# The gating unit's in-projection as seven products of two by two blocks

## The diff under test

Two chunks of weights are taken as a pair, and their product with all tokens is split into two by two blocks (halves of the contraction, halves of the tokens, the two chunks). Seven products of half-size operands, with sums of the blocks formed beforehand on VectorE, replace the eight; each product covers two blocks of 128 tokens and four k steps, in one bank. VectorE combines the seven into four quarters, which it writes into zs, and ScalarE applies GELU there, in place (the first product is copied to SBUF by ScalarE). The sums of the next pair's weights are formed during a pair, and those of the first pair and of the tokens at the end of the stage before. The gate rows move into the third pair; the mixing products move into the fourth, and their biases for half of the columns are added by ScalarE. Two products of the first pair are computed ahead. The core of the diff:

```diff
             def turn(m):
-                pe.wait_ge(s["srcT_ready"], NX * j + (NX if j == 2 and m else m + 1))
+                pe.wait_ge(s["srcT_ready"], NX * j + m + 1 if j < 2 else EVENS + (NX if m else NX - 1))
...
-            if j == 2:
-                pe.wait_ge(s["srcT_ready"], NX * j + 3)
...
+                if m == NX - 1 and l == 0:
+                    sgu_weight_sums(v, ch, 0)
...
+                    if m == NX - 1:
+                        sgu_last_sum(v, ch, 0, sgu_middle_sum(v, ch, 0))
                     dve_xn(v, ch, m)
             if l == 0:
+                sgu_token_sums(v, ch, 0)
                 dve_renorm_out(v, NX - 1, (2, 0), 2 * ((NX - 1) % 2))
+                sgu_token_sums(v, ch, 1)
...
+        ztok = at(14336, 4, KD // 2, HTOK)
+        zsum = at(19456, 4, KD // 2, CW)
         wo_tmp3 = at(18432, TP, BANK)
-        sgu_first = []
+        zpart = hcT[:, :, :].rearrange("p a b -> p (a b)").rearrange("p (i m c) -> p i m c", i=4, m=2)
+        sgu_chunks = []
         SGU_COLS = [4, 5, 6, 7, 0, 1, 2, 3]
         VMEAN = SUB0 + 1
...
+        ZBANK = [4, 5, 7, 0, 1, 6, 2]
+        MIX_BANK = [0, 1, 2, 3, 6, 4, 5, 3]
+        QUARTERS = [(0, 0, 1), (1, 1, 4), (1, 0, 5), (0, 1, 6)]
+        GELUS = [[4 * n + k + 1 for k in range(4)] for n in range(3)] + [[15, 18, 19, 20]]
+        EVENS = 3 * NX
...
+        def sgu_products(n):
+
+            S, T = [zsum[:, i] for i in range(4)], [ztok[:, i] for i in range(4)]
+            return [(sgu_weight(n, 0, 0), tokens_part(0, 0)),
+                    (sgu_weight(n, 0, 1), tokens_part(1, 0)),
+                    (S[1], T[1]),
+                    (S[2], T[2]),
+                    (S[0], T[0]),
+                    (sgu_weight(n, 1, 1), T[3]),
+                    (S[3], tokens_part(1, 1))]
+
+        def quarter(x, n, k):
+
+            nh, th, _ = QUARTERS[k]
+            c = (SGU_COLS[2 * n] + nh) * CW
+            return x[:, 2 * th:2 * th + 2, c:c + CW]
+
+        def sums_of(n):
+            return SGU_SUMS + (1 if n == 0 else 2 * n + 4)
+
+        def sgu_weight_sums(v, ch, n):
+            for _, (slot, loads) in sgu_chunks[n]:
+                v.wait_ge(s[f"chunk_in{slot}"], loads)
+            ch.mark(v.tensor_tensor(zsum[:, 0], sgu_weight(n, 1, 0), sgu_weight(n, 1, 1), ALU.add))
+            ch.mark(v.tensor_tensor(zsum[:, 2], sgu_weight(n, 0, 0), sgu_weight(n, 1, 0), ALU.subtract))
+
+        def sgu_middle_sum(v, ch, n):
+            ch.wait()
+            step = v.tensor_tensor(zsum[:, 1], zsum[:, 0], sgu_weight(n, 0, 0), ALU.subtract)
+            if n:
+                step.then_inc(s["sums_ready"], 1)
+            else:
+                ch.mark(step)
+            return ch.n
+
+        def sgu_last_sum(v, ch, n, marked):
+            if n:
+                v.wait_ge(s["sums_ready"], sums_of(n) - 1)
+            else:
+                ch.wait(marked)
+            v.tensor_tensor(zsum[:, 3], sgu_weight(n, 0, 1), zsum[:, 1], ALU.subtract).then_inc(s["sums_ready"], 1)
+
+        def sgu_token_sums(v, ch, i):
+            v.wait_ge(s["h2_dve"], renormed(3, 3 + i))
+            v.wait_ge(s["h2_act"], renormed(3, 3 + i))
+            part = slice(i * P, (i + 1) * P)
+            T = [ztok[:, t, :, part] for t in range(4)]
+            b00, b01, b10, b11 = [tokens_part(kh, th)[:, :, part] for kh in range(2) for th in range(2)]
+            ch.link(v.tensor_tensor(T[0], b01, b00, ALU.subtract))
+            v.tensor_tensor(T[1], b11, T[0], ALU.subtract).then_inc(s["sums_ready"], 1)
+            v.wait_ge(s["sums_ready"], SGU_SUMS + 2 + i)
+            ch.mark(v.tensor_tensor(T[3], T[1], b10, ALU.subtract))
+            last = v.tensor_tensor(T[2], b11, b01, ALU.subtract)
+            if i:
+                last.then_inc(s["sums_ready"], 1)
+            else:
+                ch.mark(last)
...
+        def sgu_product(pe, W, n, p):
+            a, b = sgu_products(n)[p]
+            for m in range(2):
+                if n == 0 and p == 2:
+                    pe.wait_ge(s["sums_ready"], SGU_SUMS + 2 + m)
+                for k in range(KD // 2):
+                    last = pe.matmul(ps[:, ZBANK[p], m * CW:(m + 1) * CW], b[:, k, m * P:(m + 1) * P], a[:, k, :],
+                                     start=(k == 0), stop=(k == KD // 2 - 1))
+                    if k == 0 and m == 0:
+                        W.pay(last)
             last.then_inc(s["zs_ps"], 1)
 
+        def sgu_take(W):
+            pair = []
+            for _ in range(2):
+                w = W.take(KD)
+                pair.append((w, W.taken))
+            sgu_chunks.append(pair)
+
         def pe_sgu_ahead(pe, W):
 
-            sgu_first.append(W.take(KD))
-            sgu_unit(pe, W, sgu_first[0], 0)
+            sgu_take(W)
+            pe.wait_ge(s["h2_act"], renormed(3, 2))
+            pe.wait_ge(s["h2_dve"], renormed(3, 2))
+            pe.wait_ge(s["fgated"], 7)
+            for p in range(2):
+                sgu_product(pe, W, 0, p)
 
         def pe_sgu(pe, W):
 
...
+            def mix(i):
+                m, half = divmod(i, 2)
+                if i == 5:
+                    pe.wait_ge(s["first_out"], SGU_FIRSTS + 4)
+                if i == 6:
+                    pe.wait_ge(s["part_out"], SGU_PARTS + 6 * 3 + 1)
+                if i == 7:
+                    pe.wait_ge(s["gelu_out"], 14)
+                for g in range(2 * half, 2 * half + 2):
+                    last = pe.matmul(ps[:, MIX_BANK[i], (g % 2) * CW:(g % 2 + 1) * CW], wsT[:, g, :],
                                      zs[:, m, D + g * CW:D + (g + 1) * CW], start=True, stop=True)
                 last.then_inc(s["mix_ps"], 1)
 
...
+            for n in range(4):
+                if n:
+                    sgu_take(W)
+                if n == 1:
                     pe.wait_ge(s["small_in"], 16 * 10)
-                    pe.wait_ge(s["gelu_out"], 23)
+                    pe.wait_ge(s["h2_act"], renormed(3, NX))
                     for g in range(4):
-                        last = pe.transpose(ps[:, 6, g * P:(g + 1) * P], ws[:, g, :], ident[:, :])
+                        last = pe.transpose(ps[:, 3, g * P:(g + 1) * P], ws[:, g, :], ident[:, :])
                     last.then_inc(s["wsT_ps"], 1)
...
+                for p in range(7):
+                    if n == 0:
+                        if p < 2:
+                            continue
+                        if p == 3:
+                            pe.wait_ge(s["sums_ready"], SGU_SUMS + 4)
+                    elif p == 0:
+                        pe.wait_ge(s["first_out"], SGU_FIRSTS + n)
+                    else:
+                        pe.wait_ge(s["part_out"], SGU_PARTS + 6 * (n - 1) + p)
+                    if n and p in (2, 6):
+                        pe.wait_ge(s["sums_ready"], sums_of(n) - (p == 2))
+                    if (n, p) == (2, 2):
+                        pe.wait_ge(s["part_out"], SGU_PARTS + 12)
+                        pe.wait_ge(s["v_ready"], 1)
+                        pe_gate_rows(pe, 2, False)
+                    if (n, p) == (2, 3):
+                        pe.wait_ge(s["gate_out"], 3)
+                    if (n, p) == (3, 2):
+                        pe.wait_ge(s["part_out"], SGU_PARTS + 18)
+                        pe.wait_ge(s["v_ready"], 2)
+                        for i in range(5):
+                            mix(i)
+                    if (n, p) == (3, 3):
+                        for i in range(5, 8):
+                            mix(i)
+                        pe.wait_ge(s["srcT_ready"], 2 * NX + 1)
+                    if (n, p) == (3, 4):
+                        pe.wait_ge(s["gelu_out"], 13)
+                    if (n, p) == (3, 5):
+                        pe.wait_ge(s["srcT_ready"], 2 * NX + 3)
+                    if p == 6:
+                        W.done()
+                    sgu_product(pe, W, n, p)
+                W.done()
+            pe.wait_ge(s["gelu_out"], 17)
+            pe_out(pe, W, 2, so, lambda: pe_ffn_ahead(pe, W, 1))
...
         def act_sgu(a):
...
+
+            def first(n):
+                a.wait_ge(s["zs_ps"], 7 * n + 1)
+                a.activation(zpart[:, 0], ps[:, ZBANK[0], :].rearrange("p (m c) -> p m c", m=2), ACT.Copy).then_inc(s["first_out"], 1)
+
+            def square(t):
+                a.wait_ge(s["gelu_out"], GELUS[1][3])
+                a.activation(so[:, t, :], zs[:, t, D:], ACT.Square, accum_out=stat[:, 16 + t:17 + t]).then_inc(s["v_sumsq"], 1)
+
+            def gelu(n, k):
+                a.wait_ge(s["part_out"], SGU_PARTS + 6 * n + QUARTERS[k][2])
+                x = quarter(zs, n, k)
+                a.activation(x, x, ACT.Gelu).then_inc(s["gelu_out"], 1)
+
+            def biased(m):
+                a.wait_ge(s["mix_ps"], 2 * m + 2)
+                for g in (2, 3):
+                    last = a.activation(so[:, m, g * CW:(g + 1) * CW], ps[:, MIX_BANK[2 * m + 1], (g % 2) * CW:(g % 2 + 1) * CW],
```

(145 more changed lines are left out.)

## The computation

```python
def sgu_mixer(h, w_in, v_norm, w_s, b_s, w_out):
    B, S, _ = h.shape
    z = jax.nn.gelu(h @ w_in, approximate=False)
    u, v = jnp.split(z, 2, axis=-1)
    v = rms_norm_2(v, v_norm)
    n = S // SGU_CHUNK
    vg = v.reshape(B, n, SGU_CHUNK, SGU_GROUPS, SGU_DIM // SGU_GROUPS)
    mixed = jnp.einsum('gpq,bnqgc->bnpgc', w_s, vg) + b_s.T[:, :, None]
    return (u * mixed.reshape(B, S, SGU_DIM)) @ w_out
```

## Baseline

| what | value |
|---|---|
| time, median of three runs | 2915.42 us (2908.72 to 2917.31) |
| the profiled execution's own time | 2906.42 us |
| span of its profile | 2904.7 us |
| granted TensorE clock, mean of the span (1.00 is full) | 0.978 |
| TensorE matmul, busy share of the span | 95% |
| VectorE, ScalarE, GpSimd, busy share | 42%, 21%, 17% |
| in-projection and three mixing products, 2292.8 to 2414.2 us | 121.4 us |
| in that stretch: PE, DVE, ACT busy | 121.05, 13.60, 26.43 us |
| in that stretch: granted clock, DMA share | 1.00, 0.25 |

### Profiler output for the unedited kernel

One profiled execution on the slowest core, in us unless ns is written; L12 is line 12 of the kernel. 1 busy time (PEld: TensorE's weight loads), 2 busy tenths in 40 slices (PEclk: granted clock), 3 DMA queues, 4 the chain that ended last, 5 costly groups with the idle time before them and its releaser, 6 DMA issues.

```text
span 2904.7 us, 36602 instructions
## 1 busy us (share of the span) xinstructions
PE 2745.9 (95%) x14773; PEld 2107.0 (73%) x14773; DVE 1232.5 (42%) x2317; ACT 615.6 (21%) x1188; POOL 485.4 (17%) x515
## 2 busy tenths in 40 slices
PE   7999988888997999999999998999999999999998
PEld 4676755676853778887878776588886685788883
DVE  2073761665353111111132586366663102666651
ACT  2102022332413111111131255121110121211100
POOL 2161501645611000000010015101100001011110
PEclk9999998999998999999999999999999999999999
DMA  9211142343245989998972200122221320322220
GB/s 370 101 44 44 32 153 107 102 146 120 101 179 210 351 319 329 335 331 318 330 242 68 64 1 1 58 88 87 87 80 51 113 73 30 122 87 87 80 80 29
DMA packets 214916, 403.18 MB, mean 139 GB/s; under 512 B 13650, under 2 KB 123778, under 8 KB 205570
## 3 DMA queue, kind: packets, MB, share of 16 engines
q1 hardware_dynamic: 207586, 375.15, 37.6%
q10 hardware_dynamic: 4896, 17.83, 1.6%
q0 software_dynamic: 2304, 8.39, 0.7%
HBM read 369.88 MB, written 31.46 MB: 138 GB/s over the span
## 4 chain that ended last, share of the span: by engine, by line
PE 72%; issue 20%; DVE 3%; ACT 2%; DMA 2%; POOL 1%; SPq 0%; ACTq 0%; POOLq 0%; DVEq 0%
PE ps L2984 18%; PE ps L724 8%; PE ps L1770 6%; PE ps L3058 5%; PE ps L3041 4%; PE ps L2521 4%; PE ps L3262 4%; PE ps L716 3%; PE ps L2678 2%; PE ps L1198 2%; PE ps L415 2%; PE ps L1212 2%; PE ps L796 2%; DMA ring<-in_w_mod 1%; PE ps L2702 1%
## 5 line engine op out<-in xcount | busy, mean ns | idle before, releaser
L2078 PEld LDWEIGHTS ps<-arena,ring 128*128 128x128 f32 x2944 | 334.1, 193 | 14.6 <-issue 10.5
L2078 PE MATMUL ps<-arena,ring 128*128 128x128 f32 x2944 | 334.4, 276 | 3.7 <-DMA ring<-in_w_gate 3.7
L2984 PE MATMUL ps<-arena 128*128 128x256 f32 x1056 | 240.9, 386 | 8.3 <-DVE arena L3140 8.3
L2984 PEld LDWEIGHTS ps<-arena 128*128 128x128 f32 x1056 | 204.5, 194 | 37.6 <-issue 8.7
L724 PE MATMUL ps<-hT,ring 128*128 128x512 f32 x384 | 172.1, 603 | 4.6 <-ACT ring L1337 2.0
L1770 PE MATMUL ps<-ring,hT 128*128 128x512 f32 x384 | 169.6, 597 | 3.5 <-ACT gate L2831 2.3
L2096 PE MATMUL ps<-ring,arena 128*128 128x512 f32 x368 | 164.0, 598 | 1.8
L2984 PE MATMUL ps<-hT,ring 128*128 128x256 f32 x704 | 159.1, 379 | 0.0
L3058 PE MATMUL ps<-ring,arena 128*128 128x512 f32 x352 | 151.7, 592 | 0.0
L2984 PEld LDWEIGHTS ps<-hT,ring 128*128 128x128 f32 x704 | 133.6, 190 | 18.1
L2367 DVE TENSOR_TENSOR arena<-arena,ps 128x512 f32<-128x512 f32 x23 | 15.8, 687 | 304.9 <-PE ps L2078 304.9
(11 more groups left out here) (515 smaller groups left out, 4458.6 us busy)
## 6 DMA issues: line engine op xcount, KB each, us to landing
ring<-in_ada_w SPq DMA_DIRECT2D x48, 1024.0 KB, 4.9
ring<-in_w_gate SPq DMA_DIRECT2D x46, 1024.0 KB, 6.7
ring<-in_w_up SPq DMA_DIRECT2D x46, 1024.0 KB, 5.9
ring<-in_w_down SPq DMA_DIRECT2D x46, 1024.0 KB, 4.9
ring<-in_ffn_w_up SPq DMA_DIRECT2D x44, 1024.0 KB, 5.1
ring<-in_w_mod SPq DMA_DIRECT2D x24, 1024.0 KB, 6.5
ring<-in_w_in SPq DMA_DIRECT2D x18, 1024.0 KB, 7.5
ring<-in_attn_w_in SPq DMA_DIRECT2D x14, 1024.0 KB, 6.8
```

The lines of the kernel that those rows point to most:

```text
L2078: last = pe.matmul(ps[:, t, f * P:(f + 1) * P], w[:, k, f * P:(f + 1) * P], xg[:, 4 * c + k, :], start=(c == 0 and k == 0 and f == 0), sto ...
L2984: last = pe.matmul(ps[:, u % 8, 0:HTOK], a[:, k, :], b[:, k, :], start=(k == 0), stop=(k == KD // 2 - 1))
```

## Forecast, written ahead of the run

The prediction took TensorE to bound the kernel in the in-projection. 13.8 us for 64 fewer records, less about 0.7 us, with an even start and hardly any waits in the middle, made 13 us: 2902.5 us, range 2896 to 2910.

## Measured

The edit saved 0.51% of the run time.

| | before | after |
|---|---|---|
| time, median of five runs each | 2915.42 us (2908.72 to 2917.68) | 2896.78 us (2892.4 to 2901.95) |
| ratio after to before | | 0.9949, 95% interval 0.9937 to 0.9961 |
| the profiled execution's own time, and its span | 2906.42, 2904.7 us | 2901.95, 2900.2 us |
| the stage: from the gate's multiplication behind the last down product to the first half product | 2290.69 to 2417.24: 126.55 us | 2299.23 to 2412.22: 112.99 us |

The kernel became faster by 0.51% (0.39 to 0.63%; 11 to 18 us). Each span is one execution, and the scatter between executions is of the same size as the change: the profiled execution of after reached the stage 8.5 us later than that of before, and still ended 4.5 us earlier. So the stage is compared by its own length. It became 126.55 - 112.99 = 13.56 us shorter.

What follows compares the result with a forecast made beforehand.

Steps and rivals of the forecast that it cites:

- That TensorE sets the pace of this stretch: In-projection, 2292.8 to 2413.7 us: TensorE bounds the kernel, its 512 matmul records nearly back to back, 1.5 us idle.
- 64 records of 0.216 us, 13.8 us: In-projection: 448 matmul records remain, 64 fewer at 0.216 us each, worth 13.8 us.
- An even start: Stage start: two products ahead (6.9 us) cover two sums; a 1.1 us wait replaces the 1.28 us wait for hT.
- A middle without waits: Middle: VectorE gets 24 combinings of 0.69 us and 16 weight sums of 1.1 us; about 24 us a pair suffices.
- The gate rows' copies as the tightest link: Middle of the stage: ScalarE's copying of the gate rows is the tightest, with under 1 us to spare.
- About 0.7 us lost at the end: Before the first half product: addition, GELU and copy, about 2.4 us, replace 1.9 us mixing and 1.1 us transposes.
- Nothing behind gives the gain back: Behind the stage: the 13 us gain is kept, since the stages there are TensorE's too.
- The strongest way to the other side: VectorE's and ScalarE's ordered queues hold TensorE some 4 us in each of four pairs, ending at 2918 us; no own chance.

Runs made afterwards that it cites:

- the three experiments: In order: changed kernel, one product per pair doubled, 2911.04 us; kernel before, 64 records dropped, 2898.64 us; changed kernel, pairs two to four's weight sums tripled, 2897.95 us.

## Review

### Why the prediction was right

The kernel became faster by 0.51% (0.39 to 0.63%), and the stage (from the gate's multiplication behind the last down product to the first half product of the out-projection) by 13.56 us, from 126.55 to 112.99 us, where 13 us had been forecast. **The main cause is the 64 matmul records that TensorE no longer runs.** With only one product of each pair computed a second time, and all else of the change kept, the stage took 126.80 us against 112.99 us, and the kernel was back at the time of before (ratio 0.9998, interval 0.9989 to 1.0008). With the change left out and only 64 records dropped from the kernel before (an eighth of the contraction is then not computed), the stage took 112.91 us.

- **That TensorE sets the pace of this stretch** was the first step, read from 1.5 us of idle time in front of 512 records. It held: busy time fell by 13.81 us and the stage by 13.56 us.
- **64 records of 0.216 us, 13.8 us.** The size was right: putting as many back cost 13.81 us.
- **An even start.** Two products ahead, 6.9 us, were to cover the two weight sums put in front of the normalisation, and a wait of 1.1 us was to remain for the second half of the token sums. The wait was 1.03 us. At the end of the third product, 13.5 us into the stage, the changed kernel had 48 records behind it; the kernel before had about 46 at that moment (16 ahead, then 6.5 us at 0.216 us). So the start gained about 0.4 us.
- **A middle without waits.** VectorE was to have some 24 us a pair for operations of 0.69 and an estimated 1.1 us. The weight sums took 1.23 us (the estimate was a tenth short), and in the middle TensorE did not wait. With those of pairs two to four each computed three times (one execution, 28.6 us more on VectorE), the stage grew by 2.35 us: the spare room is there, but it isn't without end.
- The Trainium skill (VectorE: DVE Perf Modes, section The TRN2 errata — SBUF-src ops pay a fixed extra latency per instruction) gives (N + 151) / 0.96 ns for an f32 addition of two tensors with N columns, which is 691 ns for 512 and, as an estimate by that formula, 1224 ns for 1024. The trace agrees, for sums and differences alike: 680 to 692 ns for 512 columns and 1217 to 1227 ns for 1024.
- **The gate rows' copies as the tightest link**, with under 1 us to spare. They had 1.35 us, and with the weight sums of pairs two to four computed three times it was this link that gave way: TensorE's next product waited 1.53 us for the copies.
- **About 0.7 us lost at the end**, because the last product still needs an addition, a GELU and a copy. From the end of the last product to the first half product it took 2412.22 - 2410.05 = 2.2 us (2406.60, the last product's start, plus 16 records), against 3.3 us before (counted alike, from 2407.04 us and 32 records), of which 1.73 us were a mixing product that now runs earlier: 0.6 us lost. So 13.8 + 0.4 - 0.6 is 13.6 us, what was measured. The forecast's terms as written do not make its 0.7 us: 2.4 us in place of 3.0 us of mixing and transposes, with the mixing product's 1.73 us still run elsewhere, are 1.1 us lost. They leave out the 0.47 us for which TensorE waited before those transposes; with it they make 0.7 us.
- **Nothing behind gives the gain back.** It held: from the first half product to the end of the span it took 487.5 us before and 488.0 us after.
- **The strongest way to the other side**, queues of VectorE and ScalarE that hold TensorE some 4 us a pair, did not come about: TensorE waited 1.0 us for VectorE in the stage, once, and 1.1 us for ScalarE at its end.

The medians of the first comparison differ by 18.6 us, more than the stage gained. That is no second cause: its interval (11 to 18 us) holds 13.6, in 17 further runs the kernel before had a median of 2909.95 us, 13.2 us above the changed kernel's 2896.78 us, and with 64 records put back the ratio to these runs was 0.9998.

The mechanism was forecast well, but that the time itself stayed in its range was in part luck. The forecast of 2902.5 us started from the median of three runs, 2915.42 us, which is 5.5 us above that of the 17. The measured 2896.78 us lies 5.7 us below the forecast and 0.8 us above the lower end of the range, 2896 us; from 2909.95 us, the same 13 us would have given 2897 us.

### What to carry to other kernels

Where TensorE runs nearly without idle time (98% busy here) and VectorE is mostly idle (16.26 of 126.55 us here), an eighth of the matmuls can be exchanged for sums on VectorE, here some 9 us of sums and combining (four of 1.23, six of 0.69) in each 24 us of products. What decided here was not the added busy time (40.3 us, at a net cost of 0.1 us) but the place at which the ordered queues meet: look for the transfer between engines with the least time to spare, here the copy of the gate rows behind squares and a square root, and test it by making the added work larger. Compare a stage by its own length in the trace when the change is of the size of the scatter between executions.

### What was not expected of the hardware

TensorE runs the same number of matmul records ahead of the stage in the two profiled executions (12271), and the one of after still reached it 8.5 us later. In the stretch from 20 to 64 us, in which weights stream at full DMA share, TensorE's granted clock was 0.92 on average in the execution of before and 0.81 in that of after, as the view that sums stretches shows. Before:

```profile
20.00:64.00 44.00, 38.49 (x200) 29.01 (x197) 13.93 (x28) 7.55 (x15) 2.04 (x7) 0.92 1.02 367
```

After:

```profile
20.00:64.00 44.00, 37.10 (x186) 27.45 (x179) 13.98 (x29) 7.16 (x14) 2.05 (x7) 0.81 1.03 368
```

At the end of this stretch after lay 3.7 us behind (the first product of the next line at 64.62 and 68.35 us). The timelines show where, before and then after:

```profile
43.80 7.17 PE L716 MATMUL ps<-ring,hcT 128*128 128x256 f32 x32 [1.63 <-DVEq L220]
...
44.56 10.14 PE L716 MATMUL ps<-ring,hcT 128*128 128x256 f32 x32 [1.64 <-DVEq L220]
```

TensorE had come to this product 0.76 us later; 0.64 us of that were there already when its first transfer landed (9.34 and 9.98 us). The product waits for nothing inside; its 32 records took 7.01 us before, at a granted clock of 1.00 (the upper level), and 9.97 us after, at 0.70 on average, between the two levels. The 64 records behind it took 13.8 us in both, at 1.00. So 3.0 of the 3.7 us are the clock. In the 20 us ahead of this product TensorE was idle for part of the time in both executions (15.92 of 19.79 us busy before, at 0.83; 14.76 of 20.53 us after, at 0.73). In the executions of the three experiments, in their order, the row of this product reads 10.12, 10.02 and 7.17 us, and they reached the stage at 2300.65, 2298.64 and 2294.53 us: both sizes come and go from one execution to the next. Why the clock rose later in some of them is not shown, and neither is where the other 4.8 of the 8.5 us arose.
